# Output projection of a decoder layer: mixed rows of tiles 0 and 1 ahead of the weights, x of both behind them

### What is the reference?

```python
mix = jnp.concatenate([o_hgrn, o_diff], axis=-1)      # (2048, 1024)
h = h + mix @ w_out[i]                                # h was x, w_out is 1024 x 1024
h = h + grouped_moe(rms_norm(h, ffn_norm[i]), w_router, w_gate[i], w_up[i], w_down[i])
...
# in grouped_moe, on the normalised rows:
aff = jax.nn.softmax(xt @ w_router, axis=-1)
```

### What does the change do?

In SyncE's program the loads of mixed rows for tiles 0 and 1 are both issued first, then the eight weight tiles, then x for tiles 0 and 1. Before, the mixed rows and x of tile 0 came first, and those of tile 1 behind the fourth weight tile. Everything after it in the queue (gain, router weights, tile 2, routing constants) keeps its order.

```diff
-            load(0, 0)
+            for t in range(2):
+                sp.dma_start(m[:, t], mix[t * P:(t + 1) * P, :]).then_inc(m_in[t], 16)
             for k in range(KD):
                 if k >= NS:
                     sp.wait_ge(whi_ok, k - NS + 1)
                     sp.wait_ge(wlo_ok, k - NS + 1)
                 sp.dma_start(wraw[:, k % NS], w_out[k * P:(k + 1) * P, :]).then_inc(w_in[k % NS], 16)
-                if k == 3:
-                    load(1, 1)
+            for t in range(2):
+                sp.dma_start(h[:, t], x[t * P:(t + 1) * P, :]).then_inc(x_in[t], 16)
             sp.dma_start(gain[:], ffn_norm.broadcast_to([P, D])).then_inc(gain_in, 16)
             sp.dma_start(wr[:], w_router.rearrange("(k p) e -> p k e", p=P)).then_inc(gain_in, 16)
             load(2, 2)
```

### What did one profiled run look like?

How to read it: one execution, slowest core, us unless ns; L and a number is a source line. 1 busy time by engine, 2 the same in 40 slices (tenths; PEclk the granted TensorE clock), 3 DMA queues, 4 the chain that set the end, 5 groups by cost and what they waited for, 6 DMA issues and landing times.

```text
span 2716.0 us, 40182 instructions
## 1 busy us (share of the span) xinstructions
PE 2489.6 (92%) x12868; PEld 2086.0 (77%) x12868; DVE 1919.9 (71%) x2764; ACT 1652.5 (61%) x2798; POOL 708.3 (26%) x693
## 2 busy tenths in 40 slices
PE   6999999997687788898699969999999999998998
PEld 5887887886576677777688858888888888876886
DVE  3475756656376789889434469999999999995452
ACT  4657658465222678778322238888888888884441
POOL 0243343434312456556100020000000000002332
PEclk9999999998899899999899969999999999998999
DMA  5578687866778805500443263446464666114442
GB/s 183 190 201 258 218 244 229 222 220 207 239 264 246 167 13 121 120 10 13 177 155 133 101 232 132 168 149 247 168 227 152 243 244 247 62 39 155 148 136 89
DMA packets 206728, 459.61 MB, mean 169 GB/s; under 512 B 15744, under 2 KB 76288, under 8 KB 202240
## 3 DMA queue, kind: packets, MB, share of 16 engines
q1 hardware_dynamic: 139040, 291.05, 31.7%
q0 software_dynamic: 67552, 166.82, 20.5%
HBM read 328.25 MB, written 129.57 MB: 169 GB/s over the span
## 4 chain that ended last, share of the span: by engine, by line
PE 48%; DVE 1%; issue 1%; ACT 0%; DMA 0%; POOL 0%; SPq 0%; ACTq 0%; DVEq 0%; POOLq 0%
PE out_psM L1911 7%; PE moe_psG L2297 3%; PE moe_psG L2299 3%; PE moe_psY L2297 3%; PE moe_psY L2299 3%; PE moe_psY L2298 3%; PE moe_psG L2298 3%; PE moe_psU L2299 3%; PE moe_psU L2297 3%; PE moe_psU L2298 3%; PE ple_psG L2650 2%; PE ple_psG L2652 2%; PE ple_psG L2651 2%; PE moe_psT L2291 1%; PE out_psL L1930 1%; PE moe_psH L2329 1%
## 5 line engine op out<-in xcount | busy, mean ns | idle before, releaser
L2217 DVE TENSOR_TENSOR moe_wl<-moe_w,keep_wh 128x1024 fp32r<-128x1024 f32 x564 | 656.6, 1222 | 46.4 <-ACT keep_wh L2143 46.0
L2143 ACT ACTIVATE keep_wh<-moe_w 128x1024 fp32r (+1 forms) x564 | 565.3, 1053 | 62.4 <-PE moe_psU L2299 34.8
L1254 POOL TENSOR_SCALAR att_pr<-att_pr,att_coef 128x512 f32<-128x512 f32 (+3 forms) x160 | 236.5, 1490 | 153.2 <-DVE att_coef L1367 110.8
L832 PE MATMUL in_psM<-in_whi,in_hhi 128*128 128x512 f32 x640 | 257.9, 403 | 8.0 <-DVE in_wlo L673 6.1
L832 PE MATMUL in_psM<-in_wlo,in_hhi 128*128 128x512 f32 x640 | 253.2, 396 | 0.0
L832 PE MATMUL in_psM<-in_whi,in_hlo 128*128 128x512 f32 x640 | 253.0, 395 | 0.0
L673 DVE TENSOR_TENSOR in_wlo<-in_wraw,in_whi 128x2048 fp32r<-128x2048 f32 (+1 forms) x64 | 146.6, 2290 | 126.2 <-ACT in_whi L539 126.2
L1278 ACT ACTIVATE att_pr<-att_psS,att_nm 128x512 f32<-128x512 f32 (+3 forms) x320 | 196.2, 620 | 48.0 <-DVE att_nm L1344 45.7
L1344 DVE TENSOR_REDUCE att_nm<-att_psS 128x2 f32<-128x1024 f32 (+3 forms) x160 | 169.8, 1062 | 45.3 <-PE att_psS L1445 29.6
L1442 PE MATMUL att_psS<-att_khi,att_qs 128*128 128x512 f32 (+3 forms) x320 | 138.6, 433 | 42.9 <-ACT att_pr L1278 39.5
L2114 POOL DMA_INDIRECT moe_x<-xn_rows,keep_xidx x47 | 49.7, 1058 | 484.0 <-PE moe_psT L2291 473.1
(11 more groups left out here) (328 smaller groups left out, 6170.1 us busy)
## 6 DMA issues: line engine op xcount, KB each, us to landing
in_wraw<-w_in SPq DMA_DIRECT2D x48, 1024.0 KB, 7.1
moe_w<-w_gate SPq DMA_DIRECT2D x16, 2048.0 KB, 10.5
moe_w<-w_up SPq DMA_DIRECT2D x16, 2048.0 KB, 15.4
moe_w<-w_down SPq DMA_DIRECT2D x16, 2048.0 KB, 21.1
decayed<-in_o POOLq DMA_DIRECT2D x16, 1796.0 KB, 9.0
rec_qk<-decayed SPq DMA_DIRECT2D x16, 1796.0 KB, 8.6
y_rows<-moe_y POOLq DMA_DIRECT2D x47, 512.0 KB, 4.4
tok<-in_st POOLq DMA_DIRECT2D x48, 256.0 KB, 4.9
```

The costliest lines, as they stand in the source:

```text
L832: last = pe.matmul(out_, l, r, start=(k == 0 and i == 0), stop=(k == KD - 1 and i == 2))
L1254: pool.tensor_scalar(pr1[:, G % 3, cut], pr1[:, G % 3, cut], coef[:, G % 2, 1, j:j + 1], None, ALU.mult).then_inc(scaled, 1)
L2143: act.activation(wh[:, ring(t, n)], raw(n, slot), ACT.Copy).then_inc(wh_ok, 1)
L2217: dve.tensor_tensor(wl[:, ring(t, n)], raw(n, slot), wh[:, ring(t, n)].bitcast(F32), ALU.subtract).then_inc(wl_ok, 1)
```

### What were the times without the change?

| What | Value |
| --- | --- |
| median of 3 runs | 2723.74 us (2715.53 to 2724.26) |
| the profiled execution's own time | 2717.73 us |
| its span | 2716.0 us |
| mean granted TensorE clock | 0.971 |
| TensorE (PE) busy | 2489.6 us (92%) |
| VectorE (DVE) busy | 1919.9 us (71%) |
| ScalarE (ACT) busy | 1652.5 us (61%) |
| output projection's products on the chain that ended last | 7% of the span |

### What happened to the run time?

The kernel needs nearly the same time, 0.22% more.

The changed kernel takes 2726.93 us (median of 15 runs, 2722.59 to 2732.78) where the kernel before takes 2721.09 us in the same session (15 runs, 2714.09 to 2725.22). The ratio is 1.0022 with a 95% interval of 1.0013 to 1.003: slower by 5.8 us, between 3.5 and 8.2 us by the interval. The profiled execution took 2724.91 us, with a span of 2723.2 us.

A forecast was written before the change was run, and what follows sets the result against it. The output projection's start was held by both first product and routing constants: 4 us gained, then 4.9 us of new waiting, about +1 us in 2720. Forecast 2723 us, range 2715 to 2730; within 0.3% given 0.92.

The forecast's parts named there:

- The first product ends 4 us sooner: Output projection start: with mixed rows issued second, TensorE's first product ends near 1339 us, some 4 us earlier.
- The constants take the early product's gain: First addition into h: VectorE needs all routing constants first, so almost none of the 4 us reaches the end.
- The constants land about 0.9 us later: SyncE's queue: both x loads, 0.45 us of issue each, now precede the routing constants, so the second product starts 0.9 us later.
- The clock: TensorE idling some 5 us before the second product: clock falling to half costs another 2.5 us, time about 2727 us.

### Why was the prediction wrong?

The prediction forecast no measurable change, 2723 us with a range of 2715 to 2730. The time, 2726.93 us, lies in the range, but the change made the kernel measurably slower, by 0.22% (0.13% to 0.3%). The 2723 us is also not quite its own sum: that gave about +1 us, and the median of before then on record was 2723.74 us.

**The main cause.** VectorE must have all routing constants before its first step. The change puts both loads of x behind the weights and ahead of those constants. One of them, and the mixed rows of tile 1, had stood where SyncE waits for free weight buffers, so that the DMA engines carried them in that time. VectorE's first step comes 2.65 us later, the first addition into h 2.50 us later, and TensorE, 4 us early with its first product, stands still for 6.19 us and comes back at half clock, which costs 1.76 us more. Together TensorE's next step, which opens with the turn of tile 3 (tiles counted from 0), starts 4.26 us late, measured from the stage's first issue; that lies within the measured 5.8 us (3.5 to 8.2). With the router weights and the routing constants moved early in the changed kernel, the addition came 6.6 us sooner, the turn of tile 3 8.0 us sooner, and the kernel took 2720.48 us, at par with the kernel before (ratio 0.9992, 0.9982 to 1.0002).

**The first product ends 4 us sooner: right.** It ended 23.2 us after the stage's first issue instead of 27.3; 1339 us was predicted, which is 23.4. The path was the predicted one as well: TensorE waited for the low parts of the weights, and the last was ready at 21.5 us (21.6 before).

**The constants take the early product's gain: right as a mechanism.** The home table released VectorE in the trace. With the constants moved early in the kernel before, no gain could be measured (ratio 0.9996, 0.9986 to 1.0006), and the addition came only 0.6 us sooner: product and constants had ended together, as predicted.

**"The constants land about 0.9 us later": the step that failed.** By VectorE's first step it was 2.65 us: the last constant was issued 1.8 us later and took 0.9 us longer to land. The prediction priced the two loads of x by their issue on SyncE, 0.45 us each, left out the time to carry their bytes, and took the stretch in which SyncE waits for weight buffers as free time of the queue. But there, 8 to 16 us after the first issue, the DMA engines were carrying 420 and 378 GB/s; with x and the second mixed rows gone from there they carried 305 and 262, 0.92 MB less in 8 us, and that had to be made up at 353 GB/s ahead of VectorE's first step: 2.6 us. Half of the 0.92 MB is missing from the first 4 us, in which the DMA engines were idle for a part (share 0.80 instead of 1.03); why they carried less in the second 4 us, though busy, is not shown. With only x moved behind the weights and the mixed rows left in their place, VectorE's first step came 1.95 us late. With only the mixed rows moved ahead, it came 0.3 us late. With the loads of tile 2 put behind the constants in the changed kernel, 1 MB less stood ahead of them, VectorE's first step came 3.57 us sooner than in the changed kernel, and the time was near before (ratio 1.0001, 0.999 to 1.0012).

**The clock: left out of the sum, and it fell.** It was named as the strongest way to a slower end, with 2.5 us on top and about 2727 us, and it did fall; its own cost was 1.76 us. That the measured 2726.93 us is so near to 2727 is luck: the constants were later than in that sum, the clock cost less, and before was 2721.09 us in the same session and not 2723.74. It falls even with the constants in time: with only the mixed rows moved ahead, TensorE waited 2.79 us and then ran 24 matmuls in 8.60 us instead of 5.72, and the kernel was slower by 0.15% (0.03% to 0.26%). So here an early first product that has to wait is worse than a late one. With 24 matmuls whose result is not used put into the changed kernel's gap, the clock stayed at full speed and the 24 matmuls of the product took 5.71 us instead of 7.30; the kernel's time did not show a gain (ratio to before 1.0015, against 1.0022).

**What stays open.** From the turn of tile 3 to the last addition the executions differ by steps of 1.64 us: 204.13 us in the changed kernel and in two others, 205.77 before and in three others, 207.42 with the gap filled. So 1.6 us of the 4.26 were not left at the stage's end in this pair of executions (248.20 and 250.82 us). Before, the first half of one product in the middle of the stage took 6.31 us where the changed kernel took 5.47, behind the same sixteen small matmuls. The chain of waits before, and after:

```profile
1519.55 1.83 PE out_psC L1950 x16
1521.38 1.67 PE out_psT L1904 x8
1523.05 6.31 PE out_psM L1911 x24
```

```profile
1529.92 1.83 PE out_psC L1951 x16
1531.75 0.90 PE out_psT L1905 x8
1532.64 5.47 PE out_psM L1912 x24
```

Whether this falls to a kernel by chance or by its shift in time isn't shown, and one profile of each can't show it. Of the two, the 4.26 us lie within the measured 3.5 to 8.2 us and the 2.62 us at the stage's end do not; the remainder is not found. With the constants moved early, the stage's last addition came 5.35 us sooner than before, of which the times show 2.2 us (4.9 sooner to 0.5 later). It was also not tried why the queue carried only 262 GB/s at a DMA share of 1.09; another execution with the same order of loads, the one with its gap filled, carried 290 GB/s there at 0.92.

### What carries over to other kernels?

Before moving a load, look at the DMA traffic of both places: a stretch in which the issuing engine waits for a buffer may be one in which the DMA engines are busy with what it has already issued, and what is taken out of it has to be carried further on. Find every load that the next step waits for, small tables too, and put these ahead of what is needed later; where two conditions end together, an improvement of one is worth little until the other moves. Finishing a TensorE stage early can be a loss where the wait behind it lowers the clock.

### What did the runs show of the hardware?

- TensorE's clock fell behind a wait of 2.79 us, eight transposes of 1.16 us and 0.57 us more of waiting; the next 24 matmuls took 8.60 us instead of 5.72. With matmuls put into the longer wait of the changed kernel it stayed at 1.00.
- A DMA issue on SyncE that takes 0.43 us elsewhere took 3.36 us for a load of 512 KB with fourteen loads issued ahead of it in the stage beside the identity's. When the order was changed, the load of an 8 KB constant that came in that place took 3.38 us, so it did not go by the size of the transfer that is issued.
